# Time mixing two pairs deep, and modulations by direct fp32 matmuls

## The diff under test

Gram matrices get two sets of buffers (in an area shared with the later weight splits) and their own two PSUM banks; the Gram matrices of the next pair are made between the solves of this one. The halves of a projection go between the level matmuls. The group norm's tail of the pair before moves behind the solves on VectorE. A modulation multiplies the raw fp32 weights by the condition, padded to 32 columns, and four matmuls write four groups of 32 partitions of one bank. The first modulation is cut in three parts on TensorE, with a norm and the low-rank projections between; the second moves between the output projection of time mixing and the feed-forward, around a norm.

```diff
 # SyncE: loads
-            for m in range(MOD_LOADS):
-                if m >= RING:
-                    sp.wait_ge(lo_ready, 2 * (m - RING + 1))
-                load("mod0", m, a["w_mod"][0, m])
-            sp.wait_ge(lo_ready, 2 * MOD_LOADS)
+            for m in range(9):
+                load("mod0", m, a["w_mod"][0, m])
             sp.dma_start(LORA, a["w_lora"]).then_inc(lora_full, 16)
+            sp.wait_ge(mod_used, 2)
             pair_block(0, 0)
+            sp.wait_ge(mod_used, 3)
             pair_block(1, 1)
+            for m in range(9, MOD_LOADS):
+                sp.wait_ge(mod_used, m - 5)
+                load("mod0", m, a["w_mod"][0, m])
...
             sp.wait_ge(z_ready, C)
-            for m in range(FFN_LOADS):
-                if (START["ffn"] + m) % RING == 0 and m < RING:
+            for m in range(MOD_LOADS):
+                if slot("mod1", m) == 0 and m < RING:
                     sp.wait_ge(wo_psum[0], 4)
                 if m >= RING:
+                    sp.wait_ge(mod_used, MOD_LOADS + m - RING + 1)
+                load("mod1", m, a["w_mod"][1, m])
+            for m in range(FFN_LOADS):
+                if m < RING:
+                    sp.wait_ge(mod_used, 2 * MOD_LOADS + m - RING + 1)
+                else:
                     sp.wait_ge(lo_ready, UNITS["ffn"] + 2 * (m - RING + 1))
                 load("ffn", m, a["w_ffn"][m])
-            for m in range(MOD_LOADS):
-                sp.wait_ge(lo_ready, UNITS["mod1"] + 2 * (m - RING + 1))
-                load("mod1", m, a["w_mod"][1, m])
 # TensorE: a modulation
-            def modulation(l):
...
-                    for n in range(4):
-                        def part(w, first, end):
-                            for k in range(2):
-                                last = mm(PS[t % 2], XHI[:, 2 * n + k, 0:P], w[:, 512 * k:512 * k + 512],
-                                          start=first and k == 0, stop=end and k == 1)
-                            return last
-                        unit(phase, 4 * t + n, 0, lambda w: part(w, n == 0, False), lambda w: part(w, False, n == 3))
+            def modulation(l, lo, hi, turned=True):
+                for t in range(lo, hi):
+                    if MOD_TILES * l + t >= 2:
+                        pe.wait_ge(row_sbuf, MOD_TILES * l + t - 1)
+                    for half in range(2):
+                        m = 2 * t + half
+                        arrived(pe, f"mod{l}", m)
+                        w = W[:, slot(f"mod{l}", m) * LOAD:(slot(f"mod{l}", m) + 1) * LOAD]
+                        for k in range(4):
+                            last = mm(PS[6 + t % 2][MW * k:MW * k + MW, :], COND[:, 4 * half + k], w[:, 512 * k:512 * k + 512],
+                                      start=(half == 0), stop=(half == 1))
+                        last.then_inc(mod_used, 1)
+                    if t > lo:
+                        turn(l, t - 1)
+                if turned:
+                    turn(l, hi - 1)
 # TensorE: a step of time mixing
             def mix_step(c, p, prep, ahead, tail):
-                for e in range(2):
-                    gram(e, c, p, 1)
+                if prep is not None:
+                    prep_lora(*prep)
                 if tail:
                     gn_mean(c - 1)
-                if prep is not None:
-                    prep_lora(*prep)
-                for e in range(2):
-                    gram(e, c, p, 2)
-                if tail:
-                    gn_var(c - 1)
                 if prep is not None:
                     prep_norm(prep[0])
                 for n in range(1, 6):
                     for e in range(2):
-                        level_z(e, c, n)
+                        level_z(e, c, p, n)
+                    if ahead is not None and n > 1:
+                        prep_project(*ahead, (n - 2) // 2, n % 2)
+                    if tail and n == 2:
+                        gn_var(c - 1)
                     for e in range(2):
-                        level_d(e, c, n)
-                    if prep is not None and n == 4:
-                        prep_coef(prep[0])
-                if prep is not None:
-                    prep_hat(prep[0])
-                for e in range(2):
-                    right_side(e, c, p)
-                for n, f in enumerate((solve0, solve1, solve2)):
-                    if ahead is not None:
-                        prep_project(*ahead, n)
-                    for e in range(2):
-                        f(e, c)
+                        level_d(e, c, p, n)
+                    if ahead is not None and n > 3:
+                        prep_project(*ahead, 2, n - 4)
                 if ahead is not None:
                     prep_gate(ahead[2])
+                if prep is not None:
+                    prep_coef(prep[0])
+                    prep_hat(prep[0])
+                right_side(c, p)
+                for n, f in enumerate((solve0, solve1, solve2)):
+                    if prep is not None:
+                        gram(n % 2, prep[0], prep[1], 1 + n // 2)
+                    for e in range(2):
+                        f(e, c, p)
+                if prep is not None:
+                    gram(1, prep[0], prep[1], 2)
                 outputs(c, p)
 # TensorE: the order of the stages
-            modulation(0)
+            modulation(0, 0, EARLY)
             norm_sum(1)
+            modulation(0, EARLY, 8)
             pe.wait_ge(lora_full, 16)
...
+            modulation(0, 8, MOD_TILES)
             pe.wait_ge(hid_sbuf, 3)
             pe.wait_ge(mixed_ready, 6)
+            pe.wait_ge(mod_ready, 2)
             prep_rkv(0, 0, 0)
...
             prep_rkv(1, 0, 1)
+            for k in range(1, 3):
+                for e in range(2):
+                    gram(e, 0, 0, k)
...
             project_out(0, HT)
+            modulation(1, 0, 6, False)
             norm_sum(3)
+            turn(1, 5)
+            modulation(1, 6, MOD_TILES)
...
             norm_sum(4, YT_BANKS)
-            modulation(1)
             norm_sum(5)
 # VectorE: a step of time mixing
             def mix_step(c, p, prep, tail):
                 if prep is not None:
                     prep_params(prep[0], prep[2], prep[1])
-                for e in range(2):
-                    gram(e, c, 1)
-                if tail:
-                    gn_centre(c - 1)
-                for e in range(2):
-                    pairs(e, c)
-                    gram(e, c, 2)
-                if prep is not None:
-                    prep_floor(prep[0])
-                    prep_scan(prep[0])
                 for n in range(1, 6):
                     for e in range(2):
                         level_z(e, c, n)
+                    if tail and n == 1:
+                        gn_centre(c - 1)
                     for e in range(2):
-                        level_d(e, c, n)
+                        level_d(e, c, p, n)
                     if prep is not None and n == 1:
+                        prep_floor(prep[0])
+                        prep_scan(prep[0])
+                    if prep is not None and n == 2:
                         prep_unit(prep[0])
-                    if tail and n == 2:
-                        gn_tail(c - 1, 1 - p)
-                    if prep is not None and n == 4:
-                        prep_bonus(*prep[:2])
                 if prep is not None:
+                    prep_bonus(*prep[:2])
                     prep_hat(*prep[:2])
+                    gram(0, prep[0], 1 - p, 1)
+                    gram(1, prep[0], 1 - p, 1)
+                    pairs(0, prep[0], 1 - p)
+                    gram(0, prep[0], 1 - p, 2)
                 for e in range(2):
                     solve2(e, c)
+                if prep is not None:
+                    gram(1, prep[0], 1 - p, 2)
+                    pairs(1, prep[0], 1 - p)
+                if tail:
+                    gn_tail(c - 1, 1 - p)
```

More of the change, by code:

```diff
@@ L148, in build @@
         CON = sb("CON", NCON)
+        with nc.sbuf_tensor("MIX", [P, 2 * NBUF * UNIT + 2 * C * TT + 4 * TT], F32) as mix_area:
+            MIX = mix_area[:, :]
         HI = sb("HI", NBUF * UNIT, F32R).rearrange("p (n x) -> p n x", n=NBUF)
@@ L208, in build @@
         GATE = scratch(0, C * TT).rearrange("p (c t) -> p c t", c=C)
-        BONUS = [scratch(0, TT) for _ in range(2)]
+        BONUS = scratch(0, C * TT).rearrange("p (c t) -> p c t", c=C)
         VN = [scratch(0, TT).rearrange("p (g i) -> p g i", g=G) for _ in range(2)]
@@ L257, in build @@
         flat = [b.rearrange("p c t -> p (c t)") for b in B]
-        ROW = [flat[2][:, 512 * i:512 * i + 512] for i in range(2)]
+        AFTER_XX = 2 * HALF + C * TT
+        ROW = [[W[:, AFTER_XX + 512 * i:AFTER_XX + 512 * i + 512] for i in range(2)],
+               [flat[2][:, 512 * i:512 * i + 512] for i in range(2)]]
         SEL = flat[1][:, D:D + TT].rearrange("p (g s) -> p g s", g=G)
@@ L319, in build @@
```

(136 more changed lines are left out.)

196 lines of the change are left out of this document (103 added, 93 removed).

## The computation

```python
def adaln(cond, mod_w, mod_b):                # mod_w: 1024 x 6144, one row of cond for each group
    m = jax.nn.silu(cond) @ mod_w + mod_b
    return jnp.split(m[:, None, :], 6, axis=-1)

def modulate(x, g, shift, scale):
    return rms_norm(x, g) * (1 + scale) + shift

for i in range(DEPTH):                        # DEPTH = 2; p and s: two groups of 128 tokens
    sh1p, sc1p, gt1p, sh2p, sc2p, gt2p = adaln(cond_p, mw, mb)   # the same for s with c
    hp = modulate(xp, n_mix_pre, sh1p, sc1p)
    if i % 2 == 0:
        op, new_state_l0 = rwkv7_time_mix(hp, zero_state, *rwkv_params)
    else:
        op, new_k_l1, new_v_l1 = context_attention(hp, l1_wqkv, l1_wo)
    xp = xp + gt1p * rms_norm(op, n_mix_post)
    hp = modulate(xp, n_ffn_pre, sh2p, sc2p)
    fp = swiglu(hp, ...) if i % 2 == 0 else top2_moe_swiglu(hp, ...)
    xp = xp + gt2p * rms_norm(fp, n_ffn_post)

def _rwkv7_step(S, inp):                      # over 128 tokens, 16 heads of 64, in both directions
    r, w, k, v, kk, a = inp
    sa = jnp.einsum('bdhij,bdhj->bdhi', S, -kk)
    S = S * w[..., None, :] + sa[..., None] * (kk * a)[..., None, :] + v[..., None] * k[..., None, :]
    return S, jnp.einsum('bdhij,bdhj->bdhi', S, r)
```

## Where the time went without the edit

| | us |
|---|---|
| median of three runs (lowest to highest) | 2120.48 (2109.75 to 2122.73) |
| profiled execution, own time / span | 2112.75 / 2111.0 |
| TensorE, VectorE, ScalarE busy in the span | 1840.9, 1400.8, 1091.5 |
| weights of the first modulation, in the chain of waits | 16 to 77 |
| first projection of time mixing begins | 115 |
| time mixing, from its first step to its last | 168 to 612 |
| one projection (eight fp32 matmuls of 256 columns) | 3.65 |
| output projection, then norms | 612 to 650, then to 674 |
| feed-forward of layer 0 begins | 674 |
| second modulation | 885 to 945 |
| attention begins | 958 |

### Profiler output for the unedited kernel

How to read it: one execution, slowest core, us unless ns; L and a number is a source line. 1 busy time by engine, 2 the same in 40 slices (tenths; PEclk the granted TensorE clock), 3 DMA queues, 4 the chain that set the end, 5 groups by cost and what they waited for, 6 DMA issues and landing times.

```text
span 2111.0 us, 32971 instructions
## 1 busy us (share of the span) xinstructions
PE 1840.9 (87%) x11460; PEld 1531.6 (73%) x11460; DVE 1400.8 (66%) x1978; ACT 1091.5 (52%) x1466; POOL 134.4 (6%) x208
## 2 busy tenths in 40 slices
PE   6657787888776999698984999999999999999997
PEld 5546666776665888577973787878787887878785
DVE  6824555444634555583215888888888898989897
ACT  6422222221112444482221877777778787878685
POOL 0022222122200000001100000000000000000000
PEclk9878889889787999899996999999999999999999
DMA  9501111101033555354422898888989897979890
GB/s 403 217 35 36 38 37 37 37 2 47 38 144 117 187 192 182 120 240 182 147 107 120 310 355 323 345 318 338 337 318 358 308 364 301 372 291 373 308 371 37
DMA packets 61371, 442.90 MB, mean 210 GB/s; under 512 B 7008, under 2 KB 8160, under 8 KB 10080
## 3 DMA queue, kind: packets, MB, share of 16 engines
q1 hardware_dynamic: 59184, 437.81, 54.2%
q10 hardware_dynamic: 1584, 2.79, 0.3%
q0 software_dynamic: 512, 1.05, 0.1%
HBM read 438.99 MB, written 2.62 MB: 209 GB/s over the span
## 4 chain that ended last, share of the span: by engine, by line
PE 79%; DVE 11%; issue 4%; ACT 3%; POOL 3%; DMA 1%; ACTq 0%; DVEq 0%; POOLq 0%
PE PS L768 30%; PE PS L794 16%; PE PS L492 4%; PE PS L545 4%; PE PS L837 3%; PE PS L524 3%; PE PS L927 2%; PE PS L625 2%; PE PS L947 2%; PE PS L842 1%; PE PS L504 1%; DVE W L1501 1%; PE PS L782 1%; PE PS L479 1%; DVE LO L1378 1%
## 5 line engine op out<-in xcount | busy, mean ns | idle before, releaser
L1378 DVE TENSOR_TENSOR LO<-W,HI 128x1024 fp32r<-128x1024 f32 x758 | 894.3, 1221 | 122.5 <-ACT HI L979 75.1
L979 ACT ACTIVATE HI<-W 128x1024 fp32r<-128x1024 f32 x758 | 785.8, 1062 | 156.1 <-PE PS L768 83.8
L768 PE MATMUL PS<-HI,XHI 128*128 128x512 f32 x968 | 391.2, 404 | 27.0 <-DVE XLO L1633 13.2
L768 PE MATMUL PS<-HI,XLO 128*128 128x512 f32 x968 | 379.2, 392 | 0.0
L768 PE MATMUL PS<-LO,XHI 128*128 128x512 f32 x968 | 292.9, 391 | 1.3 <-DVE LO L1378 0.6
L768 PEld LDWEIGHTS PS<-HI,XHI 128*128 128x128 f32 x968 | 182.3, 188 | 66.3 <-ACT HI L979 17.9
L768 PEld LDWEIGHTS PS<-LO,XHI 128*128 128x128 f32 x968 | 180.8, 188 | 45.8 <-DVE LO L1378 6.3
L768 PEld LDWEIGHTS PS<-HI,XLO 128*128 128x128 f32 x968 | 182.7, 189 | 34.9
L794 PE MATMUL PS<-HI,HHI 128*128 128x512 f32 x484 | 189.4, 391 | 1.5 <-ACT HHI L1161 1.5
L794 PE MATMUL PS<-HI,HLO 128*128 128x512 f32 x484 | 188.5, 389 | 0.0
L794 PE MATMUL PS<-LO,HHI 128*128 128x512 f32 x484 | 145.5, 389 | 0.0
(11 more groups left out here) (280 smaller groups left out, 2269.3 us busy)
## 6 DMA issues: line engine op xcount, KB each, us to landing
W<-w_exp SPq DMA_DIRECT2D x298, 1024.0 KB, 5.5
W<-w_mod SPq DMA_DIRECT2D x48, 1024.0 KB, 8.9
W<-w_ffn SPq DMA_DIRECT2D x33, 1024.0 KB, 4.8
W<-w_rkv SPq DMA_DIRECT2D x8, 1792.0 KB, 7.3
W<-w_qkv SPq DMA_DIRECT2D x8, 1536.0 KB, 6.8
W<-w_o SPq DMA_DIRECT2D x1, 4096.0 KB, 19.3
W<-w_o SPq DMA_DIRECT2D x1, 3072.0 KB, 9.6
W<-w_qkv SPq DMA_DIRECT2D x8, 256.0 KB, 2.8
```

The source lines that it names most:

```text
L768: last = mm(PS[2 * (s % 2) + g], x[:, 2 * n + k, T * g:T * g + T], w[:, 512 * k:512 * k + 512], start=(n == 0 and k == 0 and i == 0 and le ...
L979: fn(HI[:, u % NBUF], raw_unit(phase, u), ACT.Copy).then_inc(hi_ready, 1)
L1378: tt(LO[:, u % NBUF], raw_unit(phase, u), HI[:, u % NBUF].bitcast(F32), ALU.subtract)\
```

## Timing with the edit

Change in run time: -5.3%.

The median is 2003.28 us (2002.07 to 2008.48, four runs) against 2116.84 us before (2109.75 to 2122.73, four runs, the three of the table above and one more): 0.947 of the time before, 95% interval 0.9432 to 0.9507, 114 us less. The profiled execution took 2003.72 us, its span is 2002.0 us.

A forecast was written before the change was run, and what follows sets the result against it. The kernel was taken to be bound by TensorE's chain, with three stretches changed and the expert stage left as is. 2112.75 us less 149, and a little for the higher median, gave 1966 us, range 1925 to 2015.

The forecast's parts named there:

- the front: First modulation: norm, mixing inputs and low-rank projections run beside the weight stream; first projection near 90 us instead of 115, 25 less.
- the second modulation: Between feed-forward and attention: its 60 us go, loads start from the end of time mixing, feed-forward 20 us later; net 40 less.
- time mixing: Pair steps: projections fill the levels' gaps, Gram matrices go under the solves, group-norm tail leaves the levels; 84 us less in all.
- Column groups: In a modulation: the four 32-column groups must overlap, expected because two 64-column groups start 0.02 us apart.
- The step that failed: In time mixing: a pair takes 44 to 46 us instead of 58.2, saving 78 us over six pairs.
- The way to the other side: Modulations and time mixing: column groups don't overlap and projections delay the levels, giving 2145 us; chance of slower 0.02.

## Looking back

### Why the prediction was right, and where 37 us went

**Right: faster, and inside the range.** 1966 us was forecast, 1925 to 2015, and 2003.28 measured, 12 us inside the upper end. By the stages of the traces, 25 us come from the front, 40 from the second modulation and 44 from time mixing; 25, 40 and 84 were forecast. So the whole miss is in time mixing. The main causes of the gain: in the front and in time mixing, work that waited in line now runs beside other work (with the projections alone put back in line, the kernel took 2088.87 us, with the first modulation alone, 2038.56); in the second modulation, direct matmuls shortened TensorE's own work and freed VectorE for the norm ahead, which gave 32 of the 40.

**The front: right.** The first projection was to start near 90 us instead of 115, because the norm, the mixing inputs and the low-rank projections run beside the stream. It started at 89.7. With the modulation put back in one piece ahead of the norm it started at 123.2, and the kernel took 2038.56 us: here the overlap is all of the gain. The direct form may be what makes room for it: before, TensorE was busy for 60.5 of the 61 us from 16 to 77, and VectorE for 52.5; no run tried the overlap with the split. The stream ran at 423 GB/s from 29 to 60 us with the DMA engines 1.01 busy; from 2 to 77 us it was 407, against 369 before. The Trainium skill's "DMA: Bandwidth & Descriptors" puts the ceiling of the fabric at 435 GB/s (the section "Where 436 GB/s comes from"), and these traces come near it.

**The second modulation: right in size, with its reason half missed.** The forecast had the feed-forward 20 us later, attention 60 us sooner behind it, and 40 less in all; it was 22, 63 and 40. But the move itself is a small part. With direct matmuls and the old place behind the feed-forward the kernel took 2009.46 us, and from the output projection to attention 312 us, against 304 at the new place and 344 before. So 32 of the 40 come from the direct form. The old modulation ran at the pace of TensorE's own matmuls, 4.84 us a tile of 512 columns and 58 us for twelve, with ScalarE and VectorE waiting for it; the direct tile takes TensorE 2.83 us, some 34 for twelve (an estimate from these), and the modulation took 41 us instead of 61, for part of which it waited for its stream. The other 11 us came from VectorE: its norm no longer has to come before the splits, and the modulation began 5 us behind the feed-forward's result instead of 17.

**Column groups: right.** They were to overlap, and did: 0.22 us for an fp32 matmul of 512 columns and 32 outputs, where an estimate from matmuls with all 128 outputs was 0.91. The Trainium skill's "TensorE: Matmul & The Clock Gate" (Part 3, "Measured speedup vs the span model") tells of 2.38 times for three column groups; four of them gave about 4 here, by that estimate.

**Time mixing: the term that was mis-sized.** The forecast put a step at 44 to 46 us instead of 58.2, and 84 us less in all; the steps became 49.8 us, and 44 us were saved: 8.3 in each of the second to sixth steps and 8.5 in the eighth, less 4.7 in the seventh and 1.3 up to the end of the first. Three things were missed:

- The step that failed is taking 44 to 46 us a pair. The forecast gave it without a sum. The three rows of a step before, its Gram matrices, levels and the rest, add up to 47.2 us of TensorE's own work (6.66, 16.83 and 23.71); a step can't be shorter than the busy time of the engine that it is on, unless that time shrinks. It did, to 42.7 to 44.4 us, while the mean granted clock of a step rose from between 0.82 and 0.88 to between 0.97 and 1.00. But 44 to 46 us leave next to nothing for waits, and some 6 us of them stay: 2.3 between the outputs and the next step's low-rank products, while ScalarE copies, about 1.7 at the Gram matrices, which wait for VectorE's masks between the solves, and others of a microsecond or less. With six of GpSimd's products left out the steps stayed at 49.8, so GpSimd does not set them; TensorE's own work and these waits for ScalarE and VectorE do.
- The seventh step, which has no projections, was to gain with the others and lost 4.7 us (47.8 to 52.5).
- The first step was to gain as well. Its Gram matrices come one after the other in front of it, each behind VectorE's mask of the one before, and from the first projection to its end nothing was saved (111.9 us before, 113.2 after).

**What carries the 44 us is the interleaving, and it does so twice.** It fills the levels, and it keeps TensorE's clock up. With the projections back between the solves, and all the rest of the change in place, a step took 63.9 us, longer than the 58.1 before, and the kernel 2088.87 us: TensorE then waits 5 us for GpSimd in a step, and what follows runs at a granted clock of 0.50. Of the 14 us by which such a step is longer, 7.6 are waits and 6.5 the longer busy time of the same matmuls. With three quarters of the projections left out the steps were longer too, 53.7 us, with waits of 2.7 to 3.7 us for GpSimd and the clock at 0.50 behind them. The Trainium skill's "TensorE: Matmul & The Clock Gate" (Part 1) says of the clock that "the default state is throttled, and activity releases the throttle"; the falls to 0.50 behind these waits agree with it.

**The way to the other side did not occur.** The forecast named 2145 us for it, without a sum. It needed column groups that don't overlap and projections that delay the levels; the groups overlapped, and the levels took 26 us with the projections in them, 27 without them before the change.

Left open: what the Gram matrices' move between the solves is worth by itself, and the group norm's move on VectorE; no run here put them back alone. Open too is why the eighth step, with the same instructions, took 33.0 us in some runs and 29.2 in others.

### What to carry to other kernels

Before a new length is forecast for a stage, add up the busy time of the engine that it is on; a schedule removes waits, and of that sum only what a higher clock gives back (47.3 us a step before, 43.7 after). Where TensorE would wait for a slower engine's chain, put independent matmuls into the wait: they fill the time and keep the clock up for what follows, and leaving them out can make a kernel slower. Before a stage that streams weights is moved, find out what sets its pace: here it was TensorE's own matmuls, and the shorter ones, without the split, gave 32 us where the new place gave 8.5.

### What the runs showed of the hardware that was not expected

- A wait of 5 us was followed by 12 to 14 us at a granted clock of 0.50 (1.2 GHz of 2.4), although TensorE was busy again for most of them: with the projections put back between the solves, a window of 12.30 us at 0.50 had TensorE busy for 11.32; in the seventh step of the changed kernel the clock was 0.50 from 479.6, where the wait ended, to 492, with 11.4 of these 12.4 us busy. Leaving out 8 us of work a step made the kernel 22 us slower (one run), and adding 11 us of it to the seventh step made that step 1 to 3 us shorter.
- The granted clock can fall without such a wait, and not in every run: in the eighth step of the changed kernel it fell from 1.00 to 0.50 between 524 and 525 us, where no wait of TensorE since the step's start was longer than 0.8 us. The same 468 instructions ran at 1.00 throughout in three other runs, and took 29.2 us instead of 33.0.
- One core's weight stream ran at 421 GB/s over 41 us with the DMA engines 1.01 busy.
